# Two layers of a hybrid trunk on one core: a gated recurrence in half units with the other input projections between them

### What does this kernel compute?

```python
def pre_mix(x, cond, lw):
    sh1, sc1, g1, sh2, sc2, g2 = adaln(cond, lw['w_ada'], lw['b_ada'])   # silu(cond) @ w_ada + b_ada
    h = rmsnorm(x, lw['norm1_g']) * (1 + sc1) + sh1
    return split_cols(h @ lw['w_in']), (g1, sh2, sc2, g2)

def step(S, inp):                      # hgrn_scan, one chunk of one direction
    qc, kc, vc, lc = inp
    b = jnp.cumsum(lc, axis=1)
    inter = jnp.einsum('bthd,bhde->bthe', qc * jnp.exp(b), S)
    decay = jnp.exp(jnp.where(tri[None, :, :, None, None], b[:, :, None] - b[:, None, :], -jnp.inf))
    scores = jnp.einsum('btshd,bshd->bhts', qc[:, :, None] * decay, kc)
    intra = jnp.einsum('bhts,bshe->bthe', scores, vc)
    bl = b[:, -1]
    S = jnp.exp(bl)[..., None] * S + jnp.einsum('bshd,bshe->bhde', kc * jnp.exp(bl[:, None] - b), vc)
    return S, inter + intra

def post_mix(x, branches, gates, mods, lw):
    g1, sh2, sc2, g2 = mods
    x = x + g1 * merge_branches(branches, gates, lw['w_branch'], lw['w_out'])
    h = rmsnorm(x, lw['norm2_g']) * (1 + sc2) + sh2
    return x + g2 * hier_moe(h, ...)
```

### What does the change do?

- The recurrence runs in 20 half units (`HGRN_STEPS`: unit and half a) on banks 0 to 5. All seven levels and the diagonal of a half unit are scored in one fill. The diagonal is one matmul over 128 partitions with the queries zeroed per head in a new tile `qz`. The copy of the transposed keys goes from DVE to ACT.
- Banks 6 and 7 are two new slots of one bank for "half" jobs. `hi`, `hfb` and all of the old `mix_in` and `hog` become half jobs (one token tile, or 320 of the 640 tokens). 44 groups of them are placed at the 40 places of the recurrence: one after `decays(k+1)`, one after `outputs(k)`; the last place takes what is left.
- The part `first` holds `hff` and `hq` alone. The work for the second direction's gates (`forget`) is done tile by tile inside the recurrence; in layer 0, where the lower bound is zero, it is two passes shorter. `silu` replaces exp, add, reciprocal and multiply for `hq` and `hog`.
- The modulation pieces 8 to 23 are all summed by DVE, during the merge, from two side buffers with loads of their own, issued on SyncE's queue between the ring's. PE's part of each stands between a gate and a projection; that of the last one behind the last projection.
- In the norm of the recurrence's output ACT takes both logarithms and then both exponentials. The copy `lpc` is gone.

The plan:

```diff
+                same = [k for k in jobs if k.half == j.half]
+                j.slot = 2 * j.half + len(same) % 2
+                j.index = len(same) // 2
+                j.before = same[-2].n if len(same) >= 2 else None
                 jobs.append(j)
...
+        fill = [[j] for j in tm_tiles("hfb") + tm_tiles("mv") + fm_halves("hog", HOG) + fm_halves("mu", MU)]
+        fill += [[Job("mlp", (a, i0, i1), (), True) for i0, i1 in ((0, 3), (3, TILES))] for a in range(2)]
+        fill += [[j] for j in fm_halves("nak", NAK) + fm_halves("naq", NAQ) + tm_tiles("nav")]
+        u = take((l, "in", COL["sk"]), (l, "in", COL["sv"]))
+        fill += [[Job("fm", ("sk", SK, lo, lo + HALF), [u[0]], True)] for lo in (0, HALF)]
+        fill += [[Job("rope", SK, (), True), Job("tm", ("sv", LT, TILES, P), [u[1]], True)]]
+        fill += [[Job("tm", ("sv", 0, LT, P), [u[1]], True)]]
+        fill += [[j] for j in fm_halves("sq", SQ)] + [[Job("rope", SQ + a, (), True) for a in range(2)]]
+
+        part["at_step"] = {}
+        for at, group in enumerate(fill):
+            part["at_step"].setdefault(min(at, 2 * NK - 1), []).extend(group)
+        add("mix_in", sum(fill, []))
...
+        for at in range(KT * NB):
+            d, n = at // NB, at % NB
+            merge += [Job("gate", (d, n), made["gate", d, n])]
+            if at >= 3 and at % 2 == 1:
+                merge += made["S", at // 2 - 1]
+            merge += [Job("proj", (d, n), made["branch", d])]
+        merge += made["S", N_DVE_ADA - 1]
```

The weight queue on SyncE and the recurrence on PE (`tails(k)` and `decays(k)` are those of before for one half, on banks 2 and 0 to 1; `tails` waits for the exponentials and the key copy of k-1, `decays` for `ex` of k-1):

```diff
-                    if zero_from is None and READ_BY[pair - RING] > PARTS[0]["mix_in"][0].n:
+                if pair in SIDE_AT:
+                    at = SIDE_AT[pair]
+                    if at % N_DVE_ADA < 2:
+                        sp.wait_ge(job_full, job_at(l, "merge", "proj", (0, 0)) + 1)
+                        sp.wait_ge(kv_out.sem, kv_out.at(l, 5 * 16))
+                    if at >= 2:
+                        sp.wait_ge(sums_ready.sem, at - 1)
...
+                def scores(k):
+                    d, stream, i, a = HGRN_STEPS[k]
+                    pe.wait_ge(ke_ready.sem, ke_ready.at(l, k + 1))
+                    pe.wait_ge(qe_ready.sem, qe_ready.at(l, k + 1))
                     if k >= 1:
                         pe.wait_ge(score_out.sem, score_out.at(l, k))
+                        pe.wait_ge(s_ready.sem, s_ready.at(l, k))
+                    for lev in range(LEVELS):
...
+                    pe.matmul(ps[:, 3, 192:192 + 2 * P], kT[a], qz[:, a, :, :].rearrange("p e t -> p (e t)"), start=True,
+                              stop=True).then_inc(score_full.sem, 1)
...
+                def outputs(k):
+                    d, stream, i, a = HGRN_STEPS[k]
+                    pe.wait_ge(score_out.sem, score_out.at(l, k + 1))
+                    pe.wait_ge(kd_ready.sem, kd_ready.at(l, k + 1))
+                    if d == 0:
+                        pe.wait_ge(*out_of(job_at(l, "hi", "tm", ("hi", i, i + 1, BW))))
+                    for par in range(2):
+                        at, e = HD * par, 2 * a + par
+                        pe.matmul(ps[at:at + HD, 3, P:P + HD], kd[a][:, at:at + HD], hi[:, i, e * HD:(e + 1) * HD],
+                                  start=True, stop=True)
+                    for par in range(2):
+                        at, e = HD * par, 2 * a + par
+                        pe.matmul(ps[at:at + HD, 3, 0:P], hi[:, i, e * HD:(e + 1) * HD], at_[a][:, par, :], start=True,
+                                  stop=False)
+                    for par in range(2):
+                        at = HD * par
+                        mm = pe.matmul(ps[at:at + HD, 3, 0:P], st[at:at + HD, d, stream, a, :], ex[a][at:at + HD, 7, :],
+                                       start=False, stop=True)
...
+                decays(0)
+                for j in PARTS[l]["hi"][3:]:
+                    run_job(l, j)
+                for k in range(NK):
+                    scores(k)
+                    if k + 1 < NK:
+                        tails(k + 1)
+                        decays(k + 1)
+                    for j in PARTS[l]["at_step"][2 * k]:
+                        run_job(l, j)
+                    outputs(k)
+                    for j in PARTS[l]["at_step"][2 * k + 1]:
+                        run_job(l, j)
```

On ACT:

```diff
+                def decayed(k):
+                    d, stream, i, a = HGRN_STEPS[k]
+                    if k >= 2:
+                        act.wait_ge(o_full.sem, o_full.at(l, k - 1))
+                    act.wait_ge(tail_full.sem, tail_full.at(l, k + 1))
+                    act.activation(kT[a], ps[:, 2, P:2 * P], ACT.Copy).then_inc(kT_ready.sem, 1)
+                    act.activation(es[a], ps[:, 2, 0:P], ACT.Exp).then_inc(es_ready.sem, 1)
+                    act.wait_ge(decay_full.sem, decay_full.at(l, k + 1))
+                    act.activation(ex[a], banks(0, 2).rearrange("p (k t) -> p k t", k=8), ACT.Exp).then_inc(ex_ready.sem, 1)
+                for j in PARTS[l]["hi"][:3]:
+                    run_job(l, j)
+                decayed(0)
+                for j in PARTS[l]["hi"][3:]:
+                    run_job(l, j)
+                for k in range(NK):
+                    if k + 1 < NK:
+                        decayed(k + 1)
+                    for at in (2 * k, 2 * k + 1):
+                        for j in PARTS[l]["at_step"][at]:
...
+                            run_job(l, j)
+                    if k == 3:
+                        logs(l, 1)
+                    if k == 5:
```

On DVE (`forget` is that of before on tiles i0 to i1; `take_scores(k)` makes seven masked copies of 128x128 and one of 128x256):

```diff
+            def forgets(l, d):
+                dve.wait_ge(ln_out.sem, ln_out.at(l, d + 1))
+                v = lf[:, :, d * BW:(d + 1) * BW]
+                dve.tensor_tensor(v, v, lnb[d], ALU.add).then_inc(*own.tell(f_ready, f_ready.at(l, d + 1)))
...
+                def queries(k):
+                    d, stream, i, a = HGRN_STEPS[k]
+                    dve.wait_ge(ke_ready.sem, ke_ready.at(l, k + 1))
...
+                    dve.tensor_tensor(qz[:, a, :, :], fm[:, HQ + a, i * P:(i + 1) * P].unsqueeze(1).to_broadcast([P, 2, P]),
+                                      c("block", 2, HD)[:, :, 0:1].to_broadcast([P, 2, P]), ALU.mult).then_inc(*own.step())
+                    dve.tensor_copy(tot[:, a:a + 1], ex[a][:, 7, last:last + 1]).then_inc(*own.step())
                     dve.wait_ge(*own.last)
                     q = fm[:, HQ + a, i * P:(i + 1) * P].unsqueeze(1).to_broadcast([P, 8, P])
...
+                def results(k):
+                    d, stream, i, a = HGRN_STEPS[k]
+                    dve.wait_ge(o_full.sem, o_full.at(l, k + 1))
...
+                def mixed(at):
+                    for j in PARTS[l]["at_step"][at]:
+                        if j.kind == "tm" and j.arg[0] == "hfb":
+                            dve.wait_ge(*out_of(j.n))
+                            forget(l, 1, j.arg[1], j.arg[2])
+                        run_job(l, j)
+                def prepared(k):
+                    if k == 4:
+                        forgets(l, 1)
+                    if k == 5:
+                        mlp_squares(l)
+                    if k == 6:
+                        mlp_norm(l)
+                queries(0)
+                for k in range(NK):
+                    take_scores(k)
+                    if k + 1 < NK:
+                        queries(k + 1)
+                    if k >= 1:
+                        mixed(2 * k - 1)
+                    results(k)
+                    mixed(2 * k)
+                    prepared(k)
+                mixed(2 * NK - 1)
...
+                adas = [j for j in PARTS[l]["merge"] if j.kind == "ada"]
+                for j in PARTS[l]["merge"]:
+                    run_job(l, j)
+                    if j.kind == "proj" and j.arg[1] % 2 == 1:
+                        sum_ada(l, adas.pop(0))
+                for j in PARTS[l]["out"]:
+                    run_job(l, j)
```

More of the change, by code:

```diff
@@ L109, in make_plan @@
-        mix += ada(17) + fm("sq", SQ) + ada(18) + fm("mu", MU) + ada(19)
-        mix += [Job("rope", t) for t in (SK, SQ, SQ + 1)] + [Job("mlp", a) for a in range(2)]
-        add("mix_in", mix)
-        merge = []
[L113 to L117, removed]
+        add("first", tm("hff") + fm("hq", HQ))
@@ L144 @@
 PAIRS = len(UNITS) // 2
+RING_PAIRS = [pair for pair in range(PAIRS) if UNITS[2 * pair][1] != "ada" or UNITS[2 * pair][2] < 2 * FIRST_DVE_ADA]
+SIDE_PAIRS = [pair for pair in range(PAIRS) if pair not in set(RING_PAIRS)]
+RING_AT = {pair: at for at, pair in enumerate(RING_PAIRS)}
+SIDE_AT = {pair: at for at, pair in enumerate(SIDE_PAIRS)}
 EXPERT_PAIRS = ("moe_gate", "moe_up", "moe_down")
@@ L553, in run_job @@
                                            stop=(k == KT - 1))
-                elif j.kind in ("fm", "gate", "mgate", "mup"):
+                elif j.kind == "fm" and j.half:
+                    _, _, lo, hi_ = j.arg
+                    w = unit(j.units[0])
+                    for k in range(KT):
```

(17 more changed lines are left out.)

575 lines of the change are left out of this document (240 added, 335 removed).

### Where does the old version spend its time?

How to read it: one execution, slowest core, us unless ns; L and a number is a source line. 1 busy time by engine, 2 the same in 40 slices (tenths; PEclk the granted TensorE clock), 3 DMA queues, 4 the chain that set the end, 5 groups by cost and what they waited for, 6 DMA issues and landing times.

```text
span 3043.8 us, 31854 instructions
## 1 busy us (share of the span) xinstructions
PE 2726.3 (90%) x13692; PEld 1886.8 (62%) x13692; DVE 906.3 (30%) x1748; ACT 444.2 (15%) x707; POOL 254.3 (8%) x184
## 2 busy tenths in 40 slices
PE   7888889999999986999589788898999999869994
PEld 6755557565555556888478455575655555658882
DVE  1364344461111241111313533345511113311113
ACT  1111111141000021111021111112400000211112
POOL 0002200150000001000100121003400000010001
PEclk9886669999999986999758766799999999779997
DMA  6244003100111224999742100031001112169994
GB/s 257 80 129 127 1 7 127 68 1 28 69 57 54 97 83 164 367 361 370 258 147 83 56 1 1 30 115 58 1 28 69 69 70 89 64 253 362 373 360 151
DMA packets 88733, 386.95 MB, mean 127 GB/s; under 512 B 7185, under 2 KB 35217, under 8 KB 53393
## 3 DMA queue, kind: packets, MB, share of 16 engines
q1 hardware_dynamic: 64640, 298.86, 27.4%
q10 hardware_dynamic: 18192, 65.07, 5.3%
q0 software_dynamic: 5760, 20.97, 1.8%
HBM read 331.40 MB, written 53.48 MB: 126 GB/s over the span
## 4 chain that ended last, share of the span: by engine, by line
PE 84%; DVE 7%; ACT 3%; POOL 2%; DMA 2%; issue 1%; ACTq 0%; POOLq 0%; DVEq 0%
PE ps L525 34%; PE ps L623 12%; PE ps L565 7%; PE ps L631 6%; PE ps L552 4%; PE ps L661 3%; PE ps L700 3%; PE ps L779 2%; PE ps L717 2%; PE ps L719 2%; PE ps L517 2%; PE ps L615 2%; PE ps L752 1%; PE ps L763 1%; ACT h_sb L861 1%
## 5 line engine op out<-in xcount | busy, mean ns | idle before, releaser
L525 PE MATMUL ps<-h_sb,ring_sb 128*128 128x512 f32 (+1 forms) x2880 | 802.7, 438 | 4.1 <-DVE fm_sb L1093 2.5
L525 PEld LDWEIGHTS ps<-h_sb,ring_sb 128*128 128x128 f32 x2880 | 445.4, 193 | 354.8 <-issue 349.6
L623 PEld LDWEIGHTS ps<-scr_sb,ring_sb 128*128 128x128 f32 x3200 | 372.3, 194 | 25.2 <-issue 25.2
L623 PE MATMUL ps<-scr_sb,ring_sb 128*128 128x128 f32 x3200 | 376.9, 277 | 2.4 <-ACT scr_sb L897 2.4
L565 PE MATMUL ps<-ring_sb,h_sb 128*128 128x256 f32 (+1 forms) x960 | 201.4, 373 | 20.2 <-ACT h_sb L861 20.2
L565 PEld LDWEIGHTS ps<-ring_sb,h_sb 128*128 128x128 f32 x960 | 174.9, 196 | 43.1 <-ACT h_sb L861 20.4
L631 PE MATMUL ps<-ring_sb,scr_sb 128*128 128x512 f32 x400 | 179.6, 592 | 0.0
L552 PE MATMUL ps<-cond_sb,ring_sb 128*128 128x2 f32 x832 | 145.8, 312 | 32.7 <-DVE cond_sb L1045 15.8
L1118 DVE TENSOR_TENSOR scr_sb<-ps,scr_sb 128x640 f32<-128x640 f32 x48 | 39.6, 825 | 452.0 <-PE ps L525 452.0
L552 PEld LDWEIGHTS ps<-cond_sb,ring_sb 128*128 128x128 f32 x832 | 146.0, 277 | 33.7 <-DVE cond_sb L1045 15.8
L1534 POOL TENSOR_SCALAR scr_sb<-scr_sb,rinv_sb 128x640 f32<-128x640 f32 (+3 forms) x80 | 114.8, 1437 | 458.4 <-DVE rinv_sb L1378 458.2
(11 more groups left out here) (219 smaller groups left out, 2518.4 us busy)
## 6 DMA issues: line engine op xcount, KB each, us to landing
ring_sb<-ws SPq DMA_DIRECT2D x270, 1024.0 KB, 7.3
scr_sb<-sorted_rows ACTq DMA_DIRECT2D x50, 512.0 KB, 9.6
y_sorted<-fm_sb ACTq DMA_DIRECT2D x50, 512.0 KB, 9.5
sorted_rows<-cst_sb SPq DMA_DIRECT2D x1, 12800.0 KB, 49.7
lpa_sb<-lpa ACTq DMA_DIRECT2D x2, 2562.0 KB, 9.7
x_sb<-xT ACTq DMA_DIRECT2D x1, 2560.0 KB, 19.4
y<-h_sb SPq DMA_DIRECT2D x1, 2560.0 KB, 7.5
cst_sb<-cst ACTq DMA_DIRECT2D x1, 2156.5 KB, 23.3
```

What stands on the lines that cost most here:

```text
L525: mm = pe.matmul(dst[:, lo:hi_], w(k), src(k, lo, hi_), start=(k == 0), stop=(k == n_k - 1))
L623: mm = pe.matmul(dst[:, ft * P:(ft + 1) * P], w[:, k, :], hb[:, b % 2, k, :], start=(k == 0), stop=(k == KT - 1))
```

### How long did it take before?

| | |
|---|---|
| median of 3 runs | 3053.22 us (3048.19 to 3054.9) |
| the profiled execution | 3045.58 us, of which the span from first to last instruction is 3043.8 us |
| PE matmuls busy | 2726.3 us, 90% |
| DVE, ACT, POOL busy | 906.3, 444.2, 254.3 us (30, 15, 8%) |
| mean granted clock of PE | 0.888 of full speed (1.0 is 2.4 GHz, 0.5 is 1.2 GHz) |
| chain that ended last | PE 84%, DVE 7%, ACT 3% |

### Did it help?

The edit saved 6.9% of the run time.

The changed kernel takes 2842.4 us (median; 2838.08 to 2845.18), the one before 3051.01 us on the same chip: a ratio of 0.9314, 95% interval 0.9295 to 0.9333. The forecast was 2835 us. The profiled execution took 2838.08 us, 207.5 less than that of before.

A forecast was written before the change was run, and what follows sets the result against it. PE, busy 90% of the span, was taken to bound. Gains of 124.8 and 131.2 us less 38.0 for merge and out, 218.0, took 3045.6 to 2827.6; 7.6 for the median gave 2835 us, own range 2800 to 2875.

The forecast's parts named there:

- What bounds, and the gain's source: Whole kernel: PE, busy 90% of the span, bounds; gain comes from work leaving PE, its halts and its low clock.
- PE's own work in the stretch: Recurrence with projections, per layer: twenty half units, 111.7 us, and work between, 164.5 us, less 1.9 of rotary products.
- halts and what runs slowly behind them: Recurrence stretch, per layer: late forget steps, MLP jobs, sk's rotary product and low clock afterwards, together 17.3 us.
- merge, to the end of its halt and `out`, over before: Merge and output projection: modulation pieces on PE cost +11.9 us and the late last sum +7.1, 19.0 a layer.
- one half unit on PE, 5.7 us: Recurrence step: scores, diagonal, tails, decays and outputs on PE at the high clock sum to 5.7 us (5.2 to 6.1).
- The chain over ACT, POOL and DVE: Recurrence step: from its start to the end of results takes 10.4 us, hidden under PE's 12.7 or 14.5 us.
- (c): Recurrence stretch: after halts PE's clock stays low for a while, taken as 4 us, with 0 to 12 as ends.
- The `forget` steps: Steps 0 to 2: DVE's forget work on two tiles, up to 3.4 us, makes two steps 1 us late in layer 1.
- 1 (the chain is late in most steps): Rival, recurrence: chain longer than PE's work in most steps, 2 us lost a step, 80 us, 2915 us; chance 0.14.
- 2 (nothing is filled): Rival, recurrence: projections queue behind the chain, each step costs 10.4 us beside its jobs, 188 more, 3023 us; chance 0.04.
- 3 (short products hold the clock down): Rival, recurrence: short products between projections keep the clock at 0.66, 340 us more, slower than before, 3175 us; chance 0.03.
- 4 (halts vanish, 2781 us): Rival, recurrence: a step's products overlap better (5.2 us) and the halts vanish, 54 us less, 2781 us; chance 0.07.

The follow-up runs named there:

- e1: Changed kernel with only the first ten places filled and the remaining projections run behind the last step: 3029.64 us, 0.9942 of the kernel before.
- e8: Changed kernel with e2, e3, e4 and e7 together, silu of hog in step 11, norm's logarithms and roots on ACT after attention: 2743.47 us, 0.9004.
- e2: Changed kernel with the rotary product of sk moved to the end, behind those of sq: 2816.91 us, 0.9237 of the kernel before.
- e3: Changed kernel with the four MLP jobs placed one by one, in every second place, behind halves of nak or naq: 2800.95 us, 0.9195.
- e7: Changed kernel with hfb's tiles and hog's halves in turn, so a step has at most one tile of forget: 2821.61 us, 0.9263.
- e4: Changed kernel with PE's job for the last modulation piece moved from ahead of out to behind its first product: 2814.26 us, 0.9236.
- e10: e4's kernel with modulation pieces 8 to 12 on PE again, spread behind the first four jobs of hff and hq: 2861.27 us, 0.9393.
- e6: Changed kernel with modulation pieces 8 to 12 on PE again, in a row ahead of hff, no sum left ahead of out: 2870.15 us, 0.9431.
- e9: e8's kernel with four extra DVE passes writing qz in each step, as in e5: 2756.05 us, 0.904 of the kernel before.
- e5: Changed kernel with qz written four times more by DVE in each step, same values: 2868.84 us, 0.9413 of the kernel before.

### Why was the prediction right, and where two of its terms were not?

**What bounds, and the gain's source: right.** e1 keeps every part but the overlap (and of that the first ten of forty places) and loses 187 of the 209 us.

**The sum, term by term** (us of a layer, mean of both):

| | predicted | measured |
|---|---|---|
| h ready to first scores | 56.9 | 56.5 |
| PE's own work in the stretch | 274.3 | 264.9 (e8's 263.9, and 1.0) |
| halts and what runs slowly behind them | 17.3 | 29.5 |
| last `sq` to attention | 12 | 10.7 |
| h ready to attention | 360.5 | 361.7 |
| merge, to the end of its halt and `out`, over before | 19.0 | 19.8 |

The predicted work is 111.7 + 164.5 less the 1.9 us of rotary products that lie behind `sq`; in e8 a third such product lies there, the 1.0 us in the table. So the close total is partly luck: the work was 9 us too dear and the halts 12 us too cheap.

**PE's own work.** The term "one half unit on PE, 5.7 us" is 5.25 in the rows above: 1.71 + 0.63 + 0.33 + 1.72 for scores, diagonal, tails and decays, 0.86 for outputs. Outputs had been put at 1.15, between 0.7 for alike next to alike and 1.5 for shapes in turn; decays at 1.91, from a row in which they followed slow work. (The prediction's first paragraph calls the 0.98 us of the earlier trace rows one diagonal product; it is four, and the sum took it so.) Twenty times 0.45 is the 9 us. The rule of the Trainium skill (TensorEngine Tiling (Array Packing), "Key Properties"), that a change of tiling mode drains the engine, isn't to be seen at this size: the four changes of a step lie inside the 5.25 us, and no run here parts their share.

**The chain over ACT, POOL and DVE: right.** It was put at 10.4 us. In the step from 159.56 on, the way from the scores' start to the end of `results`, without the 3.05 us of `forget` in it, takes 10.1 us.

**The halts.** Two mistakes, one of place and one of size.

The place: the text ahead of the prediction speaks of 44 groups of half jobs, and the prediction puts the MLP at places 18 to 21 and `sk`'s rotary product at 37, in step 19. The list has 42 groups. The four MLP jobs are two groups of two, both in step 9; `sk`'s rotary product is at place 35 with one tile of `sv`, and the halt comes in step 18. There DVE does `queries` of step 19, too, before the rotary passes: 404.41 to 411.65 in the chain, 7.3 us instead of 5.3. The mechanism (DVE empties the slot late, in order behind its other work) is the forecast one, and e2 shows it.

The size: the MLP's halts are 4.6 + 6.4 us, more than the 7 forecast, since all four jobs meet in one step. And the 4 us for low clock were far too little. By the runs:

| halt | predicted | standing | taken away by its edit |
|---|---|---|---|
| MLP | 7 | 11.0 | 16.5 (e3) |
| `sv` | 5.3 | 7.3 | 6.7 (e2, 1.0 of it moved work) |
| `forget` | 1 | 1.9, 3.7 | 5 (e7) |
| low clock behind all | 4 | | in the three above |

The three edits account for 27.2 of the 29.5 us, each with the uncertainty of 2 us a layer. Standing still accounts for 20.2 and 22.0 us; the other 11 and 6 are work at 1.2 GHz. The step that failed is (c), which took its size from one first projection, 19.67 against 17.38 us. Around the MLP's halts alone the rows shown lose (3.18 - 1.71) + (1.15 - 0.63) + (2.18 - 1.72) + (7.45 - 4.4) = 5.5 us to the low level. In layer 1 the scores lose 0.05 us and the half projection 1.6. The ends of that term, 0 to 12, did hold it.

**The `forget` steps** were to be 1 us late each by 3.4 us of DVE work ahead of `results`. They are 0.9 us late each in layer 0, 1.9 in layer 1. Part of it is the port. In order of time, POOL's `kd` and DVE's `qz` of a step (start, us, engine, line):

```profile
167.18 0.45 POOL L1602 TENSOR_TENSOR scr_sb<-tmr_sb,scr_sb 128x128 f32<-128x128 f32 x1
...
167.26 0.66 DVE L1344 TENSOR_TENSOR qz_sb<-fm_sb,cst_sb 128x256 f32<-128x256 f32 x1 [2.25 <-POOL scr_sb L1597]
```

`kd` ends at 167.63, and `qz` 0.29 us later; in the chain it takes 0.30 us where it comes when POOL is done (275.19). So `qz` stood until POOL's instruction was over, 0.37 us. That agrees with the exclusive lock of the Trainium skill (SBUF — State Buffer, "SBUF: two separate sides"), weighed ahead of the result: it costs the chain 0.4 us a step, and time only where nothing covers the chain.

**Merge and out: right**, to a microsecond: the fifteen pieces cost 13.4 us, 0.89 each instead of 0.79, and the end 6.4 instead of 7.1. Merge has no wait for DVE or for ring pairs but the forecast one at its end, in the order of time like the earlier trace rows:

```profile
941.39 0.89 DVE o_sb L1297 x2
942.29 0.14 issue
942.42 1.84 PE ps L624 x8
944.26 5.82 PE ps L603 x12
```

The last sum ends at 942.3, PE has stood 9.0 us, and the piece itself takes 1.84 instead of 0.79. e4 gives back 10.4 a layer. The fifteen other sums are hidden, though DVE does 158 us of work in merge where it did 46. SyncE waits 207 us for sums in this stage and no ring load is late: PE shows no wait for one.

**The modulation pieces that left PE** stood in the gain with 3.47 us each. e10 and e6 put their price on PE at 26 to 34 us for five in the two orders that were tried. So, unless a better order exists, this part of the change is worth more in the new kernel than the 17.4 us that the prediction counted, less the 4.5 that merge pays for them.

**The rivals.** 1 (the chain is late in most steps): fell. Even with 1.8 us more on DVE, e9 shows it late in two steps of twenty. 2 (nothing is filled): what it would have cost is e1, 3030 us where the prediction said 3023. That this is so close is chance: the prediction had 20 bare steps of 10.4 us, e1 has 15 of which one measured 13.65. 3 (short products hold the clock down): fell, the stretch is at 1.00 outside the halts. The level goes down where PE pauses, as the argument against said, though not behind every short halt; e6 adds a case in which it stays down without a pause. 4 (halts vanish, 2781 us): not this kernel but e8, whose two stretches hold 61 us less. e8 beats 2781 because it also has the 21 us of e4 and 5 us in a shorter norm, and by some 10 us that the next paragraph leaves open.

**The medians.** 2827.6 us had been summed for the profiled execution, which took 2838.1; 7.6 us were then added for the median, which lay 4.3 us over the profiled execution. The 10 us missed are about 2 x 1.2 up to attention, 2 x 0.8 in merge and out, 3 and 1 in attention (at 119.0 us in layer 0 it ran behind a stretch at a clock of 0.83; e2, e4 and e7 have 116.5 to 116.7) and 4 in the end of layer 1 with unchanged code, of which nothing here shows the cause, less 1 in the unchanged stages ahead of the two inputs. There is a general uncertainty, too: the four single edits, each with its own stage's share added back, would put the changed kernel at 2830 to 2835 us, while it measured 2842. No run shows why. So the edits (e2, e3, e4, e7, e8) came out 5 to 23 us under what had been expected of them from 2842, and e5's 26 us are 34 in its two stretches: the shares of the stages are the surer numbers.

### What carries over to other kernels?

Filling one chain's idle time with independent work pays in full only if no single place in the list needs a slot that another in-order engine empties late: write down, for every place, the engine that empties the slot and what stands ahead of that on it, and count the places from the code, not from memory. Price a halt of PE at more than its length for the slow work behind it: here 31 us for 20.2 of standing in layer 0 and 28 for 22.0 in layer 1, 1.3 to 1.5 times. An operation that ends with a sum on another engine belongs one job later than where its input is ready.

### What did the runs show that was not expected?

- PE can be busy without a pause and stay at 1.2 GHz: five modulation pieces in a row took 34.3 us at a granted clock of 0.50 (e6). The same pieces alone between projections took 3.47 us each at 2.4 GHz, and two in a row 10.71 us (e10).
- A halt costs more than its length, and not always the same: 11.0 us of standing at the MLP jobs cost 16.5 us in the mean (e3), and 7.1 us less standing at the end of merge brought 10.4 (e4). Behind the same halts half a projection took 7.45 us in layer 0 and 5.98 in layer 1, where 4.4 is its time at the high level.
- The step that came latest with 1.8 us more on DVE was not one of DVE's own extra work, `forget`, but the one in which ACT's two logarithms and two table loads stand ahead of the exponentials: 2.0 and 2.9 us (e9).
- A bare half step of the recurrence takes 13.65 us at the low level (e1), and 5.25 us of PE's time at the high level when other work fills the gaps.
